# Order of the first stage's products, squares and normalisations

**Profiler page.** One profiled execution on the slowest core, in us unless ns is written; L12 is line 12 of the kernel. 1 busy time (PEld: TensorE's weight loads), 2 busy tenths in 40 slices (PEclk: granted clock), 3 DMA queues, 4 the chain that ended last, 5 costly groups with the idle time before them and its releaser, 6 DMA issues.

```text
span 703.6 us, 10431 instructions; the slowest of 8 cores (701.6 to 703.6 us)
## 1 busy us (share of the span) xinstructions
PE 684.9 (97%) x3835; PEld 337.8 (48%) x3896; DVE 443.2 (63%) x532; ACT 358.4 (51%) x567; POOL 89.8 (13%) x178
## 2 busy tenths in 40 slices
PE   6999999999999999999999999999999999999997
PEld 4774444444444444444444444444444444444443
DVE  2577784889889898989992331412413266666566
ACT  3776446686858676686772112021021135654654
POOL 4234611010010101010101011010110110100100
PEclk9999999999999999999999999999999999999999
DMA  8997384040413304040468140340412698576634
GB/s 191 265 243 95 48 132 61 1 61 1 60 27 35 49 12 61 1 60 2 60 107 190 22 60 8 54 58 4 61 25 35 98 171 208 155 165 165 177 97 151
DMA packets 45523, 61.13 MB, mean 87 GB/s; under 512 B 26977, under 2 KB 27297, under 8 KB 45090
## 3 DMA queue, kind: packets, MB, share of 16 engines
q0 software_dynamic: 12240, 25.20, 26.6%
q1 hardware_dynamic: 33234, 35.27, 19.4%
HBM read 69.91 MB, written 9.72 MB: 113 GB/s over the span
## 4 chain that ended last, share of the span: by engine, by line
PE 87%; DMA 5%; DVE 5%; issue 1%; ACT 1%; POOL 0%; SPq 0%; DVEq 0%; POOLq 0%; ACTq 0%
PE psA L487 58%; PE psA L675 8%; PE psA L663 7%; PE psA L453 5%; DMA ylru<-xin 4%; PE psA L495 2%; PE psA L691 2%; PE psA L521 2%; PE psA L469 1%; PE psA L509 1%; DVE S L1107 1%; DMA zy<-zy 1%; DVE mg L1160 1%; DVE mg L1069 1%; DVE S L1105 1%
## 5 line engine op out<-in xcount | busy, mean ns | idle before, releaser
L487 PE MATMUL psA<-hT,ring 128*128 128x512 bf16 x1499 | 336.0, 379 | 2.5 <-issue 0.8
L487 PEld LDWEIGHTS psA<-hT,ring 128*128 128x128 bf16 x1536 | 148.5, 98 | 176.8 <-issue 0.4
L1285 POOL DMA_DIRECT2D ring<-wst x80 | 43.1, 548 | 422.9 <-PE psA L533 214.0
L874 ACT ACTIVATE S<-psA,hb 128x1024 f32<-128x1024 f32 x16 | 17.8, 1115 | 120.0 <-PE psA L487 116.4
L1069 DVE SCALAR_TENSOR_TENSOR mg<-mg,pv 128x1024 f32<-128x1024 f32 x48 | 61.6, 1283 | 6.2 <-ACT mg L792 5.1
L675 PE MATMUL psA<-hT,zy 128*128 128x512 bf16 (+1 forms) x272 | 61.5, 379 | 0.7 <-DMA zy<-zy 0.7
L663 PE MATMUL psA<-ring,mg 128*128 128x512 bf16 (+1 forms) x272 | 61.2, 379 | 0.3 <-DVE zy L1216 0.3
L487 PE MATMUL psA<-ylru,ring 128*128 128x512 bf16 x248 | 56.1, 379 | 0.4
L487 PE MATMUL psA<-zy,ring 128*128 128x512 bf16 x248 | 55.2, 379 | 0.9 <-ACT S L874 0.4
L1192 DVE SCALAR_TENSOR_TENSOR tsg<-tsg,psA 128x128 f32<-128x128 f32 x8 | 2.3, 288 | 82.4 <-PE psA L495 82.3
L1216 DVE SCALAR_TENSOR_TENSOR zy<-psA,smalls,smp 128x1024 f32<-128x1024 f32 (+1 forms) x17 | 21.8, 1283 | 43.7 <-POOL smalls L1295 43.7
(11 more groups left out here) (128 smaller groups left out, 842.2 us busy)
## 6 DMA issues: line engine op xcount, KB each, us to landing
ring<-wst POOLq DMA_DIRECT2D x80, 256.0 KB, 7.0
yout<-ylru SPq DMA_DIRECT2D x16, 512.0 KB, 5.8
hT<-xin SPq DMA_DIRECT2D x15, 512.0 KB, 5.4
ylru<-xin SPq DMA_DIRECT2D x8, 512.0 KB, 16.0
mg<-xin SPq DMA_DIRECT2D x8, 512.0 KB, 17.4
hT<-wpg POOLq DMA_DIRECT2D x2, 1024.0 KB, 19.6
S<-pin POOLq DMA_DIRECT2D x1, 1056.0 KB, 9.7
wab<-wabx POOLq DMA_DIRECT2D x1, 512.0 KB, 7.1
```

The source lines that it names most:

```text
L487: m = mm(psA[:, BANKS[key][h], :], lhsT=ring[:, i % NRING, k, :], rhs=src[:, k, c0:c0 + 512], start=(k == 0), stop=(k == KC - 1))
L874: act(out=ta(v), in_=pair(("ma", v)), func=AF.Tanh, scale=0.5, bias=HBMA(c))._wait_ge(pe_ma, v + 1).then_inc(act_ma, 1)
L1285: ge.dma_start(out=ring[:, i % NRING].rearrange("p k n -> p (k n)"), in_=wst[i]).then_inc(d_r[i % NRING], 16)
```

**Starting point.**

- time, median of 3 runs: 705.74 us (704.05 to 756.79)
- profiled execution: time, span of the slowest core: 704.62 us, 703.6 us
- spans of the 8 cores: 701.6 to 703.6 us
- PE busy: 684.9 us (97%)
- DVE, ACT, POOL busy: 63%, 51%, 13%
- chain that ended last: PE 87%, DMA 5%, DVE 5%, issue 1%, ACT 1%

**Reference program.**

```python
h = rms_norm(x, norm_pre)                 # over 1024 features
proj = h @ w_in                           # 1024 -> 5 * 1024
u, v, g_sg, x_lru, g_lru = split(proj)
z = rms_norm(v.reshape(B, T, 4, 256), sg_norm.reshape(4, 256))   # per head group
s = chunk_spatial_mix(z, sg_w, sg_b)
y_sg = u * s * silu(g_sg)
...                                       # conv, gated recurrence: y_lru = h_t * silu(g_lru)
merged = sig_a(h) * (y_sg @ Wa) + sig_b(h) * (y_lru @ Wb)
x = x + rms_norm(merged @ w_out)
x = x + sigmoid(x @ w_ple_gate + b) * (p @ w_ple)
```

**Change tried.** V products of tiles 0 to 3 are made by single 128-column chunks (`piece(t, first, n)`: tile, first chunk, number of chunks) in an order of their own; the units of `V_UNITS`, their groups of roots, the order of `square_x`, `copy_hT`, `square_v`, `norm_x` and `norm_v`, and the places of the transposes follow a new order. A unit's bank may now be filled by pieces with other work between them. All 40 warm-up matmuls stand between the transposes of tile 0 and the first product, and tile 1's transposes behind it. The loads of x and of the first eight chunks are issued as before. The number of columns multiplied is the same.

```diff
-V_UNITS = [((0, 0), (1, 0)), ((2, 0), (3, 0)), ((0, 1), (1, 1)), ((2, 1), (3, 1)), ((4, 0), (4, 1)), ((5, 0), (5, 1)),
-           ((0, 2), (1, 2)), ((2, 2), (3, 2)), ((6, 0), (6, 1)), ((4, 2), (5, 2)), ((7, 0), (7, 1)), ((6, 2), (7, 2)),
-           ((0, 3), (1, 3)), ((2, 3), (3, 3)), ((4, 3), (5, 3)), ((6, 3), (7, 3))]
-V_UNITS += [((t, 2 * h), (t, 2 * h + 1)) for t in range(8, NT) for h in range(2)]
+V_UNITS = [((0, 0), (1, 0)), ((0, 1), (1, 1)), ((2, 0), (3, 0)), ((2, 1), (3, 1)), ((0, 2), (1, 2)), ((2, 2), (3, 2)),
+           ((4, 0), (4, 1)), ((4, 2), (5, 2)), ((5, 0), (5, 1)), ((4, 3), (5, 3)), ((6, 0), (6, 1)), ((7, 0), (7, 1)),
+           ((8, 2), (8, 3)), ((6, 3), (7, 3)), ((0, 3), (1, 3)), ((8, 0), (8, 1)), ((2, 3), (3, 3)), ((6, 2), (7, 2))]
+V_UNITS += [((t, 2 * h), (t, 2 * h + 1)) for t in range(9, NT) for h in range(2)]
 NV = len(V_UNITS)
 
 
-S_GROUPS = [((), 0), ((), 1), ((), 2), ((), 3), ((), 4), ((0,), 5), ((1,), 6), ((2, 3), 7), ((4, 5), 8), ((6, 7), 9), ((8, 9), 10),
-            ((10, 11), 11), ((12, 13), 12), ((14, 15), None)]
-S_GROUPS += [((2 * t, 2 * t + 1), t + 5 if t + 5 < NT else None) for t in range(8, NT - 2)]
-S_GROUPS += [((no,), None) for no in range(NV - 4, NV)]
+S_GROUPS = [((), 0), ((), 1), ((), 2), ((), 3), ((0,), 4), ((1,), 5), ((), 6), ((2, 3), None), ((4,), 7), ((5,), 8), ((6,), 9),
+            ((7,), 10), ((8, 9), None), ((10, 11), None), ((12,), 11), ((), 12), ((13, 14), 13), ((15, 16), None),
+            ((17, 18), 14), ((19, 20), 15), ((21, 22), None), ((23,), 16), ((24, 25), None), ((26, 27), None),
+            ((28, 29), None), ((30,), None), ((31,), None), ((32,), None), ((33,), None)]
 X_GROUP = {x: g for g, (vs, x) in enumerate(S_GROUPS) if x is not None}
...
-    return 2 if no < 2 else 2 * (no % 2)
+    vs = S_GROUPS[V_GROUP[no]][0]
+    return 4 - 2 * (len(vs) - vs.index(no))
...
-    take(("T", 0), [t_bank(0)])
-    take(("T", 1), [t_bank(1)])
-    ahead = {0: (2, 3), 2: (4,), 3: (5,), 6: (6,), 8: (7,), 11: (8,)}
     for no in range(NV):
         take(("v", no), [(no + 4) % 6])
-        if no >= 15 and no % 2:
-            ahead[no] = (no // 2 + 2,) if no // 2 + 2 < TDMA else ()
-        for t in ahead.get(no, ()):
-            take(("T", t), [t_bank(t)])
+    for t in range(TDMA):
+        take(("T", t), [t_bank(t)])
...
-            def v_half(no):
-                t, q = V_UNITS[no][0]
-                n = rows(t)
+            filled = [0] * NV
+            def piece(t, first, n):
+                no = next(no for no, items in enumerate(V_UNITS) if (t, first // 2) in items)
                 b = BANKS[("v", no)][0]
-                wait_empty(te, ("v", no))
-                if q == 0:
-                    wait_hT(te, t)
+                if filled[no] == 0:
+                    wait_empty(te, ("v", no))
+                c0 = V_UNITS[no].index((t, first // 2)) * 256 + first % 2 * 128
+                r = rows(t)
                 for k in range(KC):
-                    i = mm(psA[0:n, b, :].rearrange("p (s t) -> p s t", s=4), lhsT=hT[:, k, t * 128:t * 128 + n],
-                           rhs=ring[:, 2 * q:2 * q + 4, k, :], start=(k == 0), stop=(k == KC - 1))
-                i.then_inc(pe_v, 1)
-            def v_quarter(no, at):
-                t, q = V_UNITS[no][at]
-                b = BANKS[("v", no)][0]
-                if t == 0:
-                    wait_chunk(2 * q)
-                    wait_chunk(2 * q + 1)
-                if at == 0:
-                    wait_empty(te, ("v", no))
-                if q == 0:
-                    wait_hT(te, t)
-                for k in range(KC):
-                    i = mm(psA[:, b, at * 256:(at + 1) * 256].rearrange("p (s t) -> p s t", s=2), lhsT=hT[:, k, t * 128:(t + 1) * 128],
-                           rhs=ring[:, 2 * q:2 * q + 2, k, :], start=(k == 0), stop=(k == KC - 1), skip_group_check=True)
-                if at:
+                    i = mm(psA[0:r, b, c0:c0 + n * 128].rearrange("p (s t) -> p s t", s=n), lhsT=hT[:, k, t * 128:t * 128 + r],
+                           rhs=ring[:, first:first + n, k, :], start=(k == 0), stop=(k == KC - 1), skip_group_check=True)
+                filled[no] += n
+                if filled[no] == 4:
                     i.then_inc(pe_v, 1)
-            def v_pair(no):
-                v_quarter(no, 0)
-                v_quarter(no, 1)
...
             te.wait_ge(pool_id, 1)
+            transposes(0)
             warm(16)
-            transposes(0)
             warm(8)
+            warm(16)
+            wait_chunk(0)
+            wait_hT(te, 0)
+            piece(0, 0, 1)
             transposes(1)
-            warm(16)
-            for s in range(2):
-                wait_chunk(s)
-                for at in range(2):
-                    wait_hT(te, at)
-                    for k in range(KC):
-                        i = mm(psA[:, BANKS[("v", 0)][0], at * 256 + s * 128:at * 256 + (s + 1) * 128], lhsT=hT[:, k, at * 128:(at + 1) * 128],
-                               rhs=ring[:, s, k, :], start=(k == 0), stop=(k == KC - 1), skip_group_check=True)
-            i.then_inc(pe_v, 1)
+            wait_hT(te, 1)
+            piece(1, 0, 1)
+            wait_chunk(1)
+            piece(0, 1, 1)
+            wait_chunk(2)
+            piece(0, 2, 1)
             transposes(2)
+            piece(1, 2, 1)
+            piece(1, 1, 1)
+            wait_hT(te, 2)
+            piece(2, 0, 1)
+            piece(2, 1, 1)
+            piece(2, 2, 1)
+            wait_chunk(3)
+            piece(2, 3, 1)
             transposes(3)
-            v_pair(1)
-            v_pair(2)
+            piece(0, 3, 1)
+            piece(1, 3, 1)
+            wait_hT(te, 3)
+            piece(3, 0, 1)
+            piece(3, 3, 1)
+            piece(3, 1, 1)
+            wait_chunk(4)
+            piece(2, 4, 1)
+            piece(3, 2, 1)
+            piece(3, 4, 1)
+            piece(1, 4, 1)
             transposes(4)
-            v_pair(3)
+            piece(0, 4, 1)
+            wait_chunk(5)
+            piece(0, 5, 1)
+            piece(1, 5, 1)
+            piece(2, 5, 1)
             transposes(5)
-            v_half(4)
-            v_half(5)
-            v_pair(6)
+            piece(3, 5, 1)
+            wait_hT(te, 4)
+            piece(4, 0, 4)
+            wait_hT(te, 5)
+            piece(5, 4, 2)
             transposes(6)
-            v_pair(7)
-            v_half(8)
+            piece(4, 4, 2)
+            piece(5, 0, 4)
+            wait_chunk(6)
+            wait_chunk(7)
+            piece(4, 6, 2)
             transposes(7)
-            v_pair(9)
-            v_half(10)
-            v_pair(11)
+            piece(5, 6, 2)
+            wait_hT(te, 6)
+            piece(6, 0, 4)
             transposes(8)
-            v_pair(12)
-            v_pair(13)
-            v_pair(14)
-            v_pair(15)
-            for t in range(8, NT):
-                if t + 1 < TDMA:
-                    transposes(t + 1)
-                v_half(2 * t)
-                v_half(2 * t + 1)
+            wait_hT(te, 7)
+            piece(7, 0, 4)
+            wait_hT(te, 8)
+            piece(8, 4, 4)
+            piece(6, 6, 2)
+            piece(7, 6, 2)
+            piece(0, 6, 2)
+            transposes(9)
+            piece(1, 6, 2)
+            piece(8, 0, 4)
+            piece(2, 6, 2)
+            piece(3, 6, 2)
+            piece(7, 4, 2)
+            piece(6, 4, 2)
+            for t in range(9, NT):
+                wait_hT(te, t)
+                piece(t, 0, 4)
+                piece(t, 4, 4)
...
             act(out=npre, in_=psA[:, 0:2, :].rearrange("p a b -> p (a b)"), func=AF.Copy)._wait_ge(dve_xn, 2).then_inc(act_npre, 1)
             square_x(3)
             copy_hT(2)
+            square_v(0)
             square_x(4)
-            square_v(0)
+            square_v(1)
             square_x(5)
-            square_v(1)
             copy_hT(4)
             square_x(6)
             square_v(2)
             square_v(3)
+            square_v(4)
             square_x(7)
-            square_v(4)
+            copy_hT(6)
             square_v(5)
             square_x(8)
             square_v(6)
-            copy_hT(6)
+            square_x(9)
             square_v(7)
-            square_x(9)
+            square_x(10)
+            copy_hT(8)
             square_v(8)
             square_v(9)
-            square_x(10)
             square_v(10)
-            copy_hT(8)
             square_v(11)
+            square_v(12)
             square_x(11)
-            square_v(12)
+            square_x(12)
...
             norm_v(0)
             copy_hT(5)
+            norm_v(1)
             norm_x(6)
-            norm_v(1)
-            norm_x(7)
             norm_v(2)
             norm_v(3)
+            norm_x(7)
+            norm_v(4)
+            copy_hT(7)
             norm_x(8)
-            norm_v(4)
             norm_v(5)
-            copy_hT(7)
+            norm_v(6)
             norm_x(9)
-            norm_v(6)
```

(73 more changed lines are left out.)

**Estimate beforehand.** TensorE, busy 97% of the span, was taken to bound the kernel. Of at most 2.6 + 1.5 + 1.3 = 5.4 us, less than half was expected: net gain about 2.3 us, giving 703.4 us, range 701.0 to 705.6 us.

**Outcome.** Slower: a run takes 0.77% more time than it did.

The changed kernel takes 709.95 us (median of 7 runs), the kernel before 704.67 us (median of 7): a ratio of 1.0077, 95% interval 1.0067 to 1.0088, or 5.4 us slower. Medians are over all runs; ratios and their intervals leave out the executions in which one die showed a lower granted clock and took some per cent longer, as happened with either kernel. I had forecast 703.4 us. The profiled execution of the change has a span of 708.5 us on its slowest core, core 1, and 704.0 to 708.5 us over the eight.

The account below looks back on a forecast made before the run.

Parts of the forecast that it names:

- a gain in the first stage reaches the end: Whole kernel: TensorE is busy 97% of the span, so time saved in the first stage should reach the end almost whole.
- an earlier first product: Start: warm-up fills tile 1's 2.42 us wait; first product some 1.5 us before 16.29 us, if its chunk has landed.
- a removed wait for tile 6's copy: First stage: tile 6's copy, on ScalarE behind tile 8's square, goes ahead of it, removing the 1.44 us gap.
- an earlier fast pace: First 32 narrow products, 98 ns each: with fewer gaps they may reach 56 ns earlier, worth up to 1.3 us.
- some waits for banks: Around 40 to 45 us: six units open in all six banks, roots taken in groups, so a bank may be waited for.
- once the first stage is under way it hardly stops until the end: TensorE from the first stage on: claimed almost never to stop, so first-stage savings reach the end almost whole.
- Single 128-column products cost next to nothing at full pace: First stage, work cut into single chunks: claimed to cost next to nothing at 56 ns per 128-wide product.
- the strongest rival: Banks emptied late, behind tiles not landed: TensorE waits twice, 3.8 us each, ending at 711 us; no separate chance given.
- the most that could be had: Upper limit of the gain: 2.6 + 1.5 + 1.3 = 5.4 us, of which less than half was expected.
- two waits taken away: First stage: TensorE's two idle gaps after its products have begun, 1.17 and 1.44 us, 2.6 us together.

**Why the prediction was wrong.**

The prediction argued that TensorE bounds the kernel, so that a gain in the first stage reaches the end. It expected 2.3 us of gain from an earlier first product, a removed wait for tile 6's copy and an earlier fast pace, less some waits for banks, and came to 703.4 us. The kernel took 709.95 us against 704.67: slower, not faster.

**The main cause.** TensorE stops for 2.4 to 4.4 us with 48 products of the first stage left, and on seven of eight cores its clock falls behind the stop. The new order on VectorE puts the normalisation of tile 14 behind the scaling of four more units. Tiles from 10 on are transposed by a DMA, and tile 14's copy now starts in the crowd of a 512 KB load of weights (wab), so it comes late twice over. The kernel before, core 1, in the timeline of PE and in the view of the instructions on `hT`:

```profile
83.97 10.53 PE L487 MATMUL psA<-hT,ring 128*128 128x512 bf16 x48
```

```profile
L1383 SPq DMA_TRANSPOSE hT<-ylru x1: 1217/1217/1217, 64.8 to 64.8; - x1
...
DMA to landing us min/median/max: 4.3/4.3/4.3
```

On this core, before: copy issued at 64.8 us, flight (issue to landing) 4.3, landed 69.1; needed at 73.6 (84.0 less 48 products of 216 ns); 4.5 us to spare. After: issued 70.4 (5.6 later), flight 7.1 (2.8 longer), needed at 73.3 (0.3 earlier). 4.5 - 5.6 - 2.8 - 0.3 = -4.2 us, and the profile shows a gap of 4.39 us. With only the normalisations of tiles 14, 15 and 16 moved forward again the ratio to the kernel before went from 1.0077 to 1.0008; with only those three moved back in the kernel before it became 1.0075. With the order of the change kept and only wab's load moved, from 70.9 to 81.6 us on core 1, it was 1.0016, the copy's flight 3.1 us and the gap 0.3 us. Neither lateness nor crowding alone does the harm.

That two queues slow each other fits what the Trainium skill says in "DMA: Bandwidth & Descriptors", section "Queues, rings and completion order": each DMA engine takes turns, packet by packet, between the queues that have work. The trace agrees as far as it goes: with wab's load moved away tile 14's copy flew 3.0 to 3.1 us on all eight cores, beside it 6.0 to 7.1 us on seven and 5.2 us on the eighth; in the kernel before, where a 256 KB load of weights was in flight with it, it was 3.9 to 5.8 us. No run separates the taking of turns from other ways in which two transfers can slow each other.

**The step that failed** is "once the first stage is under way it hardly stops until the end", taken over from the kernel before. It was true of the old order, which had tile 14's copy there 3 us or more before its need. I looked for new waits only where the change was densest, below 50 us, and did not follow the order on VectorE to tile 16, though the change moved the normalisations of tiles 14, 15 and 16 too. In its place the runs show a stop of 2.4 to 4.4 us for tile 14's transposed copy, on all eight cores, and the slow products behind it.

**A price that was left out.** Behind the gap the granted clock was 0.50 to 0.76 between 75 and 80 us on seven of the eight cores, and 48 products that take 10.64 us at the full clock took 12.09 to 13.55 us. With the gap filled by products that nobody reads, the clock stayed at 1.00 and 2.3 of the 5.4 us came back. Of the rest, 0.6 us is left even with the stall removed, so by this estimate the gap itself cost 5.4 - 2.3 - 0.6 = 2.5 us, about as much as the clock. Each term comes from a ratio that is uncertain by 0.7 to 1 us.

**The start.** First product earlier by 1.5 us: right and more, 1.3 to 3.9 us core by core and 2.1 in the median of the two profiled executions. Fast pace earlier: right; the 40 warm-up products on core 1 average 3.61 / 40 = 90 ns, and the first eight real ones take 0.61 us, where the first 32 before took 98 ns each on the slowest core. Single 128-column products cost next to nothing at full pace: right; a later group of 16 takes 1.06 us, 66 ns each with the pipeline's tail of the last. The Trainium skill gives 56 ns in "TensorE: Matmul & The Clock Gate", section "Wait — 56ns, not 53.3ns?", and the kernel's eight 128-wide products in 0.45 us agree.

**The banks.** Two waits of 3.8 us for a bank that is emptied late were the strongest rival, with 711 us. These waits came, near 35 and 47 us on all eight cores, but are only 0.33 to 0.69 and 0.81 to 0.84 us. The time came near the rival's by luck, by another way.

**The size of the gain.** The largest term of the most that could be had, 2.6 us for two waits taken away, brought nothing. Tile 6's wait went, but new ones came: 0.9 us for tile 1's copy and 0.4 us for tile 2's on every core, and the two waits for banks. Idle time of TensorE between its first product and tile 14's, as the timelines show it, was 1.8 to 3.5 us over the eight cores before (3.0 in the median) and 2.5 to 5.1 us after (2.9). So what reached the stall was the earlier start: TensorE was ready for tile 14's products 0.2 to 2.2 us earlier than before, 1.7 us in the median of the profiled executions. Even with the stall gone, by the three normalisations moved forward, the gain does not show in the metric. On one chip a core's span was 700.7 us in the median against 701.45, so a typical core gains 0.75 us, a third of what I forecast. But the slowest of the eight, which is what counts, was at 702.2 against 702.1: 5 of 80 core spans lay above 702.5 us, against 2 of 144 of the kernel before. What holds single cores back is partly visible: with wab's load late, core 2 of the profiled execution (704.1 us) stopped at 25 us for 2.43 us in the middle of a group of 8 products, waiting for nothing that the profile shows:

```profile
21.73 3.21 PE L452 MATMUL psA<-ring,hT 128*128 128x128 bf16 x52
27.37 1.92 PE L452 MATMUL psA<-ring,hT 128*128 128x128 bf16 x20 [2.43 <-issue]
```

and its clock was at 0.59 over the next stretch:

```profile
28.00:32.00 4.00, 4.00 (x47) 4.00 (x45) 0.22 (x1) 1.82 (x2) 0.00 (x0) 0.59 1.05 266
```

Cores 1 and 3 of that execution stop for 1.79 and 2.06 us after the same product, and core 1 of the changed kernel for 1.68 us. The traces hold a trail that I had not followed. On these four cores a packet of 16 KB on the queue that the profile lists as q8, instruction, begins late, at 23.7 to 24.7 us (24.7 on core 2 here), and TensorE goes on 1.3 to 1.6 us after the packet's end; where there is no such stop, in all the kernels with the order of the change, it has begun by 23.6 us. That points at TensorE waiting for its instructions while the DMA engines are full (a share of 1.05 in the row above). No run was made on it, so the cause is not shown.

**What to carry to other kernels.**

When a change reorders an engine's queue, list for every transfer that hangs on it the issue time, the flight and the time of need, to the end of the stage and not just where the change is dense; an engine that never waits may owe that to a few us of slack per tile. A flight read beside other traffic is not the transfer's own: a copy of 3 us took 7 beside one load, and moving a load that nobody is waiting for can be worth nearly as much as moving the late work. Price a new gap on TensorE at its length and up to nearly as much again for the clock behind it: in these runs 0 to 2.9 us on a core, behind gaps of 1.9 to 4.4 us.

**What the runs showed that I had not expected.**

- The length of a gap alone does not tell whether the clock falls. In the kernel before with late normalisations, core 5 stopped for 3.04 us and did the next 32 products in 7.18 us, the full pace; core 7 stopped for 1.96 us and took 8.87 us.
- When an awaited DMA and an unrelated instruction end together, the profile can name the wrong one: cores 0 and 1 blamed VectorE for the gap that the six others put down to the copy. With the normalisations early, core 3's 0.50 us wait for tile 13's copy was put down to VectorE as well.
- TensorE can stop for 1.7 to 2.4 us in mid-group with no wait in the profile: at the same product on one core of the changed kernel and on three with wab's load late, each time a 16 KB packet on the instruction queue came late and ended 1.3 to 1.6 us before TensorE went on.
